# Unread matmuls ahead of the waits of the attention steps

**Profiler page.** One profiled execution on the slowest core, in us unless ns is written; L12 is line 12 of the kernel. 1 busy time (PEld: TensorE's weight loads), 2 busy tenths in 40 slices (PEclk: granted clock), 3 DMA queues, 4 the chain that ended last, 5 costly groups with the idle time before them and its releaser, 6 DMA issues.

```text
span 1620.1 us, 22323 instructions
## 1 busy us (share of the span) xinstructions
PE 1541.4 (95%) x7942; PEld 1295.8 (80%) x7942; DVE 1244.1 (77%) x1293; ACT 982.9 (61%) x1093; POOL 87.9 (5%) x85
## 2 busy tenths in 40 slices
PE   6997999999978989999999999999999999999998
PEld 5986999999945868878878877877887887887886
DVE  6995545446775468888888888888888888888886
ACT  6564443345453356677676676667667667667674
POOL 1001010012210000000000000000000000000000
PEclk8998999999977979999999999999999999999999
DMA  8930345445360169989988989898998998998992
GB/s 335 178 114 26 130 144 182 157 143 185 129 218 1 53 233 353 355 329 354 356 330 350 357 329 353 346 369 322 339 364 336 342 366 323 348 353 343 343 356 108
DMA packets 64322, 431.39 MB, mean 266 GB/s; under 512 B 7861, under 2 KB 10165, under 8 KB 13712
## 3 DMA queue, kind: packets, MB, share of 16 engines
q1 hardware_dynamic: 57312, 412.38, 67.3%
q0 software_dynamic: 3616, 12.28, 3.2%
q10 hardware_dynamic: 3344, 6.05, 1.1%
HBM read 422.55 MB, written 9.14 MB: 266 GB/s over the span
## 4 chain that ended last, share of the span: by engine, by line
PE 86%; DVE 5%; issue 4%; ACT 3%; DMA 1%; POOL 1%; ACTq 0%; DVEq 0%; POOLq 0%
PE bank L332 25%; PE bank L334 25%; PE bank L333 25%; PE bank L370 3%; PE bank L718 2%; ACT w_hi L1015 1%; DVE w_lo L1401 1%; PE bank L354 1%; PE bank L700 1%; PE bank L701 1%; PE bank L588 1%; DVE oe_lo L1543 0%; DVE d_lo L1498 0%; PE bank L674 0%; PE bank L614 0%
## 5 line engine op out<-in xcount | busy, mean ns | idle before, releaser
L1401 DVE TENSOR_TENSOR w_lo<-land,w_hi 128x2048 fp32r<-128x2048 f32 x224 | 504.0, 2288 | 109.8 <-ACT w_hi L1015 108.8
L1015 ACT CAST w_hi<-land 128x2048 fp32r<-128x2048 f32 x224 | 417.5, 1912 | 3.5 <-issue 3.5
L332 PE MATMUL bank<-w_hi,xe_hi 128*128 128x512 f32 x896 | 365.7, 408 | 0.6 <-DVE xe_lo L1487 0.6
L333 PE MATMUL bank<-w_lo,xe_hi 128*128 128x512 f32 x896 | 355.2, 396 | 0.0
L334 PE MATMUL bank<-w_hi,xe_lo 128*128 128x512 f32 x896 | 354.5, 396 | 0.0
L1018 ACT CAST d_hi<-land 128x2048 fp32r<-128x2048 f32 x112 | 214.2, 1913 | 125.3 <-PE bank L334 125.3
L1498 DVE TENSOR_TENSOR d_lo<-land,d_hi 128x2048 fp32r<-128x2048 f32 x112 | 256.7, 2292 | 24.2 <-ACT d_hi L1018 18.0
L334 PEld LDWEIGHTS bank<-w_hi,xe_lo 128*128 128x128 f32 x896 | 168.8, 188 | 40.9
L332 PEld LDWEIGHTS bank<-w_hi,xe_hi 128*128 128x128 f32 x896 | 168.7, 188 | 34.8 <-issue 1.0
L333 PEld LDWEIGHTS bank<-w_lo,xe_hi 128*128 128x128 f32 x896 | 169.2, 189 | 33.1
L332 PE MATMUL bank<-d_hi,heT_hi 128*128 128x512 f32 x448 | 179.1, 400 | 5.5 <-DVE heT_lo L1520 5.5
(11 more groups left out here) (241 smaller groups left out, 2151.5 us busy)
## 6 DMA issues: line engine op xcount, KB each, us to landing
land<-in_w_expert SPq DMA_DIRECT2D x336, 1024.0 KB, 5.4
land<-in_w_dense SPq DMA_DIRECT2D x54, 1024.0 KB, 4.9
rel_rows<-rb POOLq DMA_DIRECT2D x1, 3072.0 KB, 36.0
bias<-rel_rows ACTq DMA_DIRECT2D x4, 512.0 KB, 4.7
X<-in_x SPq DMA_DIRECT2D x4, 288.0 KB, 5.7
out_y<-X SPq DMA_DIRECT2D x2, 576.0 KB, 2.8
Us<-in_state POOLq DMA_DIRECT2D x1, 1088.0 KB, 9.8
out_conv_s<-Us POOLq DMA_DIRECT2D x1, 1088.0 KB, 8.6
```

What stands on the lines that cost most here:

```text
L332: pe.matmul(out, w[0], x[0], start=start, stop=False)
L333: pe.matmul(out, w[0], x[1], start=False, stop=False)
L1015: act.copy(w_hi[n % RING][:], land[(DENSE + u) % LAND][:]).then_inc(hi_done, 1)
L1401: dve.tensor_tensor(w_lo[n % RING][:], land[slot][:], w_hi[n % RING][:].bitcast(F32), ALU.subtract).then_inc(split, 1)
```

**Old kernel.**

- median of the runs: 1621.89 us
- profiled execution, its own time: 1621.87 us
- its span: 1620.1 us
- TensorE busy: 1541.4 us (95%)
- VectorE busy: 1244.1 us (77%)
- ScalarE busy: 982.9 us (61%)
- mean granted TensorE clock: 0.97
- chain that ended last: PE 86%, DVE 5%, issue 4%, ACT 3%

**Task.**

```python
def sink_attend(s, sinks, v, eq):
    ...
    m = jnp.maximum(jnp.max(s, axis=-1, keepdims=True), sink)
    p = jnp.exp(s - m)
    denom = jnp.sum(p, axis=-1, keepdims=True) + jnp.exp(sink - m)
    return jnp.einsum(eq, (p / denom).astype(v.dtype), v)
```

**Patch.** A list `FILL` says how many matmuls `keep_busy` issues in each step, ahead of the wait for that step's probabilities. They multiply the identity with 256 columns of constants into the bank that the step's first transposes overwrite. Two waits stand ahead of them, for the earlier readers of that bank.

```diff
+FILL = [6, 4, 3, 3, 4, 3, 3, 3, 3]
...
+            def keep_busy(out, n):
+
+                for _ in range(n):
+                    pe.matmul(out[:, 0:256], ident, con[:, 0:256], start=True, stop=True)
+
             def attend(s):
 
+                if s == 0:
+                    pe.wait_ge(kq_sd, 2 + KT_D)
+                if TURNS[s] >= 2:
+                    pe.wait_ge(pT_ready, TURNS[s] - 1)
+                keep_busy(bank[4 + TURNS[s] % 2], FILL[s])
                 pe.wait_ge(pn_ready, s + 1)
                 for m in range(TURNS[s], TURNS[s + 1]):
```

**Predicted.** The prediction took TensorE, often at 1.2 GHz, to bound the attention. Its terms, +0.7 +12 -2.5 -7.5 -2, summed to +0.7 us, giving 1622.6 us, range 1616 to 1629 us.

**After the run.** About level: a run takes 0.27% more time than it did.

The kernel with the change takes 1626.14 us (median of 9 runs, 1623.72 to 1628.36); the kernel before takes 1621.89 us (9 runs, 1620.39 to 1622.69). The ratio is 1.0027, with a 95% interval of 1.0017 to 1.0037: 4.2 us or 0.27% slower. The spread has grown too, from 2.3 to 4.6 us.

A forecast was written before the change was run, and what follows sets the result against it.

The forecast's parts named there:

- The work added: Attention: 32 added matmuls cost 16 to 30 us of TensorE's time; about 12 us of the later 26 start on the path.
- The first step: First attention step: six fillers cover a 3.90 us softmax wait, last 5.7 us, end 1.8 us late; some 0.7 us arrives.
- The forecast's opening: Attention: TensorE nearly always ends the waits, and much of its work runs at 1.2 GHz.
- That the clock is the gain: Attention: the change removes nothing; what the fillers may buy is a higher clock in the two slow stretches.
- the step that failed: Attention's two slow stretches: a higher clock gives back 2.5 us in the first and 7.5 us in the second.
- the second slow stretch: Begins in the sample step's 32-column products; probably still comes but ends several us earlier, worth some 7 to 8 us.
- The first term: First slow stretch, to about 475 us: ends early, about 2 to 3 us back by the fifth step's scores.
- The second: Second slow stretch: ends earlier, 7.5 us back in the sum, from products, scores and transposes.
- What was absorbed: Attention: faster work finds VectorE not ready, and about 2 us of fillers are absorbed in that time.
- That the shift reaches the end: After the attention: the sum of +0.7 us reaches the kernel's end, as the experts stay behind TensorE.

The follow-up runs named there:

- the first trace: The profiled execution of the changed kernel with all 32 fillers, no further edit, the fastest of its nine runs: 1623.72 us.

**Why the forecast held in its range and missed in one term.**

The main cause of the measured +4.2 us: 19 of the 32 unread matmuls stand where TensorE waits for nothing, so 10.7 us of them lie on the chain that sets the end, and the clock that they lift shortens the chain by less than that. In a traced execution of the median time the attention takes 74.9 us, against 71.1 us before; routing is 0.3 us longer, the experts 0.3 us, and the part ahead of the attention 0.4 us shorter. (The attention is the time from the start of the last head mean to the first matmul of the output projection, routing the time from there to the first expert matmul.)

**The work added.** The forecast took 0.5 us for an unread matmul at 2.4 GHz and 0.95 us at 1.2 GHz, and about 12 us for the 26 behind the first of the nine attention steps. They showed at 0.50 and 0.95 us on the chain (three in 1.49 us, three in 2.86 us), 10.74 us in all, with those of the second and the eighth step hidden. Right in kind and nearly in size. Of this, 4.9 us stand in the third to fifth steps, between 475 and 492 us, where the granted clock of the kernel before was 0.98 already.

**The first step.** Six matmuls in a gap of 3.9 us were to end 1.8 us late, of which 0.7 us was to arrive. With these six alone the kernel took 1621.95 us against 1621.90 us: nothing. They took 4.0 us in the changed kernel, not 5.7, as the clock rose meanwhile, and 2.9 us in the trace with them alone. The waits added with them are free by the same run. The forecast's opening, that TensorE nearly always ends the waits in the attention, doesn't hold here: from 449 to 470 us the chain of the kernel before is with a transfer, VectorE and ScalarE, and TensorE's work runs beside it. Two of its rows (start, us, what):

```profile
449.22 4.24 DMA bias<-rel_rows
...
466.34 1.83 ACT w_hi L780 x2
```

**That the clock is the gain.** Right. The granted clock over the attention rose from 0.72 to 0.93 in one execution and to 0.88 in another. With unread matmuls of 32 rows in the same places, as long at the same clock, it stayed at 0.69 and the kernel took 1635.3 us; with 128 rows it took 1626 us. So the lift gives back some 9 us of the 13.4 us that they cost without it. The Trainium skill, "TensorE: Matmul & The Clock Gate", section "What's actually happening", puts it as "the default state is throttled, and activity releases the throttle". This case agrees and narrows it: a TensorE busy with 32-row matmuls for 5.4 us at a stretch (clock 0.50 from 455 to 475 us) didn't release it.

**The size of the gain: the step that failed.** The forecast had 2.5 us back by the fifth step's scores and 7.5 us from the second slow stretch. The first term was 2.2 us in one execution and 0.7 us in the one of median time. The second was 5.9 us (the sample products from 7.50 to 5.54 us, the stretch from the sixth step's transposes through the ninth's scores from 7.46 to 4.59 us, the seventh step's transposes with the wait behind them from 2.0 to 1.0 us), and 4.4 us in the median one, where the sample products took 7.01 us. The forecast didn't say which products its 7.5 us held. The figure is reached only with the seventh step's (3.68 us before, 1.90 us after), and these a higher clock can't bring forward: they run beside VectorE's and ScalarE's softmax chain, which sets the end from there on. Three matmuls in the sixth step, which alone lift the clock there, cost 2.9 us and bring 3.2 us.

**What was absorbed.** About 2 us was expected. In the first trace, 3.0 us of unread matmuls between the fifth step's scores and the fourth step's transposes lengthened that stretch by 1.8 us (4.46 to 6.25 us), and 1.9 us in the fifth step lengthened the time from the fourth step's transposes to the sample products by 1.55 us. From the seventh step's transposes to the output projection it is 13.5 us before and 13.7 us after, although 1.5 us of unread matmuls lie on that part of the chain: 1.0 us is the clock's gain on those transposes, counted above, and 0.3 us was absorbed. In all 1.8 us, near the forecast.

**The clock falls again.** The forecast had the clock lifted or not, step by step. The runs showed that what is gained in one step can be lost in the next. With three unread matmuls in the sixth step alone (beside the first six) the kernel took 1624.75 us, not the 1616 to 1620 us expected: the clock came up and fell again just behind a wait of 2.2 us for the softmax, and the last products and transposes ran at 1.2 GHz with nothing to hide them. The kernel before had its slow products behind that wait and its exposed ones at full speed. The unread matmuls of steps two to five gained 1.5 us by the seventh step and lost 2.6 us after it in the same way. With the first six and either half of the later ones (those of steps two to five, or of six to nine) the kernel was 0.2% slower.

**The spread.** The same program took 1621.3 us with a mean clock of 0.981 and 1631.9 us with 0.975. As an estimate, the difference in clock, 0.006 of some 1625 us, is about 20 us at 1.2 GHz and up to 10 us of lost time, nearly the whole difference of 10.7 us. In the two traced executions of the changed kernel, 1623.7 and 1626.0 us, TensorE's waits are alike and the falls of the clock aren't. The same page of the Trainium skill notes in that section that the slow start of one kernel varies from run to run with its timing against the gate. The two traces show such a variation at a fall in the middle of a kernel, and not what it comes from. No trace shows an execution of the changed kernel above 1626 us, so where the slowest lose their last 5 us is open.

**That the shift reaches the end.** Right, to a few tenths: from the first expert matmul to the end it is 1038.8 us before and 1039.0 to 1039.2 us in all seven traces of the variants, even where the experts' first matmuls ran at the low clock for 2 us longer.

With the measured terms of the execution of median time the sum for the attention reads 0 + 10.7 - 0.7 - 4.4 - 1.8 = +3.8 us (3.9 us measured), where the forecast had 0.7 + 12 - 2.5 - 7.5 - 2 = +0.7 us. The gain was taken 4.9 us too large, and the other terms together came out 1.8 us lower than forecast, which hid part of that. The time came to 1626.1 us, inside the range of 1616 to 1629 us, and outside the "within 0.2%" that was held likeliest (0.43; slower by more than that had 0.32).

**What to carry to other kernels.**

Matmuls that keep the clock up are free only in the idle time of TensorE; price each place by the engine that ends its wait, and set against it only the work that TensorE itself then holds up. Look at where the slow stretches lie before lifting them: a slow stretch hidden behind another engine costs nothing, and lifting it can move the next fall onto exposed work. Take more than one trace where the clock moves, as one execution of the changed kernel showed a loss of 0.9 us in the attention and another 3.9 us.

**What the hardware showed that was not expected.**

- 32-row matmuls keep TensorE as long as 128-row ones (374 and 379 ns a record of 256 columns at full clock), and did not lift the clock: 0.69 against 0.93 and 0.88 over 448 to 522 us.
- The clock fell 1.4 us after an idle time of 3.67 us had ended (at 471.6 us, with the products already running), and in another execution of the same program it didn't fall after the same wait. In the kernel with the first six and three in the sixth step it fell at 513.4 us, behind an idle time of only 2.21 us.
- The clock came up 2 us later in the expert matmuls of the changed kernel, and the 1039 us from the first of them to the end grew by 0.2 to 0.4 us at most; the traces don't show by themselves what makes up the rest.
